# The second block's output projection with all of its products in split fp32r

### What is the reference?

```python
GDN_WIDTH = 512; MLA_WIDTH = 1024; LRU_WIDTH = 512

def hybrid_layer(x, ...):
    h = rmsnorm(x, norm_gain)
    proj = h @ w_in
    ...
    o_a = rmsnorm(o_a, gdn_out_norm).reshape(B, S, GDN_WIDTH).astype(dt) * jax.nn.silu(gz)
    ...
    o_b = causal_block_attention(qf.transpose(0, 2, 1, 3), kf.transpose(0, 2, 1, 3),
                                 vm.transpose(0, 2, 1, 3)).astype(dt) * jax.nn.silu(mz)
    ...
    o_c = rg_lru(u, ...).astype(dt) * jax.nn.silu(lz)

    mixed = jnp.concatenate([o_a, o_b, o_c], axis=-1)
    return x + mixed @ w_out
```

### Which lines change?

The direct half of `wo2` becomes a group of split chunks of its own, `wo2a`. The fp32 inputs `oc` and `oa` are split too: ScalarE writes their high parts (`oc_hi`, `oa_hi`) into free regions, VectorE writes the rests in place. TensorE does the new half of tiles 0 and 1 first, then finishes both tiles, then goes on tile by tile. `follow_half` makes ScalarE split the next chunk when a new half is complete. The direct ring no longer carries `wo2`. The diff, with the hunks for the host's arrays cut:

```diff
--- before.py
+++ after.py
@@ -170,11 +170,11 @@
     per = {"pa": 2, "ph": 2, "qr": 2, "qn": 2, "kn": 2, "vv": 2}
     for job in psum_plan():
         g, l, n = job[0], job[1], job[-1]
+        if g == "wo2":
+            split += [("wo2a", l, m) for m in {0: (0, 1), 1: ()}.get(n, (n,))]
         if g in SPLIT:
             split.append(job)
-        if g == "wo2":
-            direct.append((job, job))
-        elif g in per and n % per[g] == 0:
+        if g in per and n % per[g] == 0:
             direct.append((job, (g, l, n + per[g] - 1)))
     return split, direct
 
@@ -183,6 +183,7 @@
 
     at = {job: n for n, job in enumerate(psum_plan())}
     split, direct = weight_chunks()
+    at.update({("wo2a", l, j): at["wo2", l, 0 if j == 1 else j] - (0.03 if j == 1 else 0.05) for l in range(DEPTH) for j in range(KT)})
     todo = [(-9, "layer", 0), (-7, "transforms", 0), (-6, "bias rows", 0)]
     todo += [(at[split[n - 4]] + 0.1 if n >= 4 else -10 if n < 2 else -8, "split", n) for n in range(len(split))]
     for n in range(len(direct)):
@@ -217,6 +218,7 @@
     "exp_rest": (DEPTH,), "beta_decay": (DEPTH,), "egb": (DEPTH, H), "dexp": (DEPTH, NT), "qg": (DEPTH, H),
     "XT0": (DEPTH, NT), "Mt": (DEPTH, NT), "Mt_next": (DEPTH, LV - 2, NT), "state0": (DEPTH,), "on_sq": (DEPTH, H),
     "cq_sq": (DEPTH, 5), "cq_norm": (DEPTH, 3), "ckv_norm": (DEPTH, 2), "qr_rot": (DEPTH, 4), "qr_sb": (DEPTH, 4),
+    "oc_hi": (DEPTH, 4), "oc_rest": (DEPTH, 4), "oa_hi": (DEPTH, 4), "oa_rest": (DEPTH, 4), "wo2_half": (DEPTH, KT),
     "kr_hi": (DEPTH,), "kr_lo": (DEPTH,), "qr_hi": (DEPTH, MH), "qr_lo": (DEPTH, MH), "mmax": (DEPTH, MH, NT), "mp": (DEPTH, MH, NT), "mixed": (DEPTH, 12),
 }
 
@@ -356,7 +358,11 @@
         lu, lr, li, la, lbb = (view(rb, n, 4, S) for n in ("lt", "XT", "X", "qg", "at"))
         lw = arena[:, rb["spare"]:rb["spare"] + 512].rearrange("p (g j c) -> p g j c", g=2, j=4)
         row_q, row_k = rs[0:H, :], arena[0:H, rb["Mt"] + 2 * S:rb["Mt"] + 3 * S]
+        oa_rest = typed("oa_rest", rb["oa"], 4 * S).rearrange("p (h s) -> p h s", h=4)
+        oc_rest = typed("oc_rest", rb["oc"], 4 * S).rearrange("p (h s) -> p h s", h=4)
         kr_parts = typed("kr_parts", rb["mq"], 3 * S).rearrange("p (n s) -> p n s", n=3)
+        oc_hi = typed("oc_hi", rb["v"], 4 * S).rearrange("p (h s) -> p h s", h=4)
+        oa_hi = typed("oa_hi", rb["X"], 4 * S).rearrange("p (h s) -> p h s", h=4)
         qr_parts = typed("qr_parts", rb["Pm"], MH * S).rearrange("p (h s) -> p h s", h=MH)
         rows = typed("rows", rb["spare"], 3 * S)[0:PAIR, :].rearrange("p (n s) -> p n s", n=3)
         rows_all = rows
@@ -1019,16 +1025,34 @@
                         mvalues(h - 1)
                 mvalues(MH - 1)
                 tile("mz", MH - 1)
-                share = [(oc[:, j, :], ("lz_used", l, 3)) for j in range(4)] + \
-                        [(oa[:, j, :], ("mixed", l, j)) for j in range(4)]
-                for j in range(KT):
+                own = [(oc_hi[:, j, :], oc_rest[:, j, :], ("oc_hi", l, j), ("oc_rest", l, j)) for j in range(4)] + \
+                      [(oa_hi[:, j, :], oa_rest[:, j, :], ("oa_hi", l, j), ("oa_rest", l, j)) for j in range(4)]
+
+                def own_half(j):
+
                     ps = take("wo2", l, j)
-                    w = direct_w(("wo2", l, j), KT)
-                    for k, (src, wait) in enumerate(share):
+                    n = SPLIT_AT["wo2a", l, j]
+                    hi, lo = (part[:, n % 2, :].rearrange("p (k n) -> p k n", k=KT) for part in (w_hi, w_lo))
+                    pe.wait_ge(hi_done, n + 1)
+                    for k, (part, rest, part_made, rest_made) in enumerate(own):
                         if j == 0:
-                            pe.wait_ge(*after(*wait))
-                        mm(ps[:, 0:S], w[:, 0, k, :], src, start=k == 0, stop=False)
-                    split_tile("wo2", l, j, parts=None if j else f"V{l}", ps=ps)
+                            pe.wait_ge(*after(*part_made))
+                        mm(ps[:, 0:S], hi[:, k, :].bitcast(F32R), part.bitcast(F32R), start=k == 0, stop=False)
+                    pe.wait_ge(lo_done, n + 1)
+                    for k, (part, rest, part_made, rest_made) in enumerate(own):
+                        mm(ps[:, 0:S], lo[:, k, :].bitcast(F32R), part.bitcast(F32R), start=False, stop=False)
+                    for k, (part, rest, part_made, rest_made) in enumerate(own):
+                        if j == 0:
+                            pe.wait_ge(*after(*rest_made))
+                        ins = mm(ps[:, 0:S], hi[:, k, :].bitcast(F32R), rest.bitcast(F32R), start=False, stop=False)
+                    ins.then_inc(up("wo2_half", l, j), 1)
+                    return ps
+
+                begun = own_half(0), own_half(1)
+                split_tile("wo2", l, 0, parts=f"V{l}", ps=begun[0])
+                split_tile("wo2", l, 1, ps=begun[1])
+                for j in range(2, KT):
+                    split_tile("wo2", l, j, ps=own_half(j))
             column_sums(("ss", "F"), [(hs["F"][:, 0, :], ("sq_acc", 1))])
 
 
@@ -1051,8 +1075,18 @@
                 f = KT * width(split[n])
                 a(w_hi[:, n % 2, 0:f].bitcast(F32R), wraw[:, n % 2, 0:f], ACT.Copy).then_inc(hi_done, 1)
 
+            def follow_half(l, j):
+
+                act.wait_ge(*after("wo2_half", l, j))
+                if SPLIT_AT["wo2a", l, j] + 2 < len(split):
+                    split_weights(SPLIT_AT["wo2a", l, j] + 2)
+
             def await_split(*job):
 
+                if job[0] == "wo2":
+                    l, j = job[1:]
+                    for m in {0: (1,), 1: ()}.get(j, (j,)):
+                        follow_half(l, m)
                 act.wait_ge(*full(*job))
                 if SPLIT_AT[job] + 2 < len(split):
                     split_weights(SPLIT_AT[job] + 2)
@@ -1060,6 +1094,8 @@
             def parts_hi(ph, src, wait):
 
                 for k in range(KT):
+                    if ph[0] == "V" and k == 4:
+                        follow_half(int(ph[1]), 0)
                     act.wait_ge(*wait(k))
                     a(h_hi[:, k, :].bitcast(F32R), src[:, k, :], ACT.Copy).then_inc(up("h_hi", PARTS[ph], k), 1)
 
@@ -1497,9 +1533,16 @@
                     mkeep(h, i)
                     if i == 0 and h:
                         keep_values(h - 1)
+                    if 8 <= n < 12:
+                        act.wait_ge(*after("qr_lo", l, MH - 1))
+                        a(oc_hi[:, n - 8, :].bitcast(F32R), oc[:, n - 8, :], ACT.Copy).then_inc(up("oc_hi", l, n - 8), 1)
                 act.wait_ge(*read("gz", l, H - 1))
                 a(zg[:, 0:4, :], zg[:, 0:4, :], ACT.Silu).then_inc(up("z_silu", l, 0), 1)
                 a(zm[:, 0:4, :], zm[:, 0:4, :], ACT.Silu).then_inc(up("z_silu", l, 1), 1)
+                act.wait_ge(*full("ms", l, MH - 1, NT - 1))
+                for h in range(4):
+                    act.wait_ge(*after("mixed", l, h))
+                    a(oa_hi[:, h, :].bitcast(F32R), oa[:, h, :], ACT.Copy).then_inc(up("oa_hi", l, h), 1)
                 keep_values(MH - 1)
                 keep(("mz", l, MH - 1), zm[:, MH - 1, :])
                 a(zm[:, 4:8, :], zm[:, 4:8, :], ACT.Silu).then_inc(up("z_silu", l, 2), 1)
@@ -2078,6 +2121,10 @@
                     mweigh(h, i)
                     if n + 2 < len(todo):
                         mlogits(*todo[n + 2])
+                    if 10 <= n < 14:
+                        dve.wait_ge(*after("oc_hi", l, n - 10))
+                        v.tensor_tensor(oc_rest[:, n - 10, :].bitcast(F32R), oc[:, n - 10, :], oc_hi[:, n - 10, :],
+                                        ALU.subtract).then_inc(up("oc_rest", l, n - 10), 1)
                 for j in range(8):
                     dve.wait_ge(*after("z_silu", l, j // 4))
                     if j < 4:
@@ -2086,6 +2133,10 @@
                     else:
                         dve.wait_ge(*read("mo", l, j - 4))
                         v.tensor_tensor(ob[:, j - 4, :], ob[:, j - 4, :], zm[:, j - 4, :], ALU.mult).then_inc(up("mixed", l, j), 1)
+                for j in range(4):
+                    dve.wait_ge(*after("oa_hi", l, j))
+                    v.tensor_tensor(oa_rest[:, j, :].bitcast(F32R), oa[:, j, :], oa_hi[:, j, :],
+                                    ALU.subtract).then_inc(up("oa_rest", l, j), 1)
                 dve.wait_ge(*after("z_silu", l, 2))
                 for j in range(4, MH):
                     dve.wait_ge(*read("mo", l, j))
@@ -2108,7 +2159,7 @@
...
-                for ph, src, job in ((f"M{l}", PA, ("wo", l, 0)), (f"V{l}", ob, ("wo2", l, 0))):
+                for ph, src, job in ((f"M{l}", PA, ("wo", l, 0)), (f"V{l}", ob, ("wo2a", l, 0))):
                     starts[SPLIT_AT[job] + 2] = ph, src
...
```

(8 more changed lines are left out.)

### What did one profiled run look like?

The page is one execution under the profiler, slowest core; times in us unless marked ns, Lnnn a source line. Parts: engine busy times, 40 slices in busy tenths (PEclk is TensorE's granted clock), DMA queues, the critical chain, the costliest instruction groups (busy, mean ns, idle before and its releaser), DMA issues.

```text
span 2295.8 us, 24781 instructions
## 1 busy us (share of the span) xinstructions
PE 2155.7 (94%) x9408; PEld 1542.6 (67%) x9408; DVE 1309.1 (57%) x1932; ACT 886.7 (39%) x1394; POOL 583.9 (25%) x266
## 2 busy tenths in 40 slices
PE   8999999997999999988998998999989899989997
PEld 4777864675777764666766876775567578667754
DVE  4787845537787844547588734342165987244322
ACT  4432354433422354433463224443135533244520
POOL 2333320333233320333332200122233322002230
PEclk8999999998999999998998999999989999999999
DMA  6323321422313321332221012122232200111221
GB/s 220 104 68 100 115 65 46 146 83 83 115 56 101 106 73 47 120 94 85 77 73 46 11 47 74 37 64 104 76 119 77 74 28 19 55 56 47 92 83 55
DMA packets 48012, 180.20 MB, mean 78 GB/s; under 512 B 5522, under 2 KB 6418, under 8 KB 46488
## 3 DMA queue, kind: packets, MB, share of 16 engines
q1 hardware_dynamic: 47800, 178.49, 24.5%
q10 hardware_dynamic: 96, 0.13, 0.0%
HBM read 163.92 MB, written 14.68 MB: 78 GB/s over the span
## 4 chain that ended last, share of the span: by engine, by line
PE 72%; DVE 22%; ACT 3%; issue 2%; DMA 1%; DVEq 0%; ACTq 0%
PE bank L557 12%; PE bank L566 11%; PE bank L571 11%; PE bank L648 5%; PE bank L792 4%; PE bank L1030 4%; PE bank L660 2%; PE bank L1004 2%; PE bank L984 1%; PE bank L667 1%; PE bank L731 1%; PE bank L805 1%; PE bank L745 1%; DVE rs L1536 1%; DVE arena L1684 1%
## 5 line engine op out<-in xcount | busy, mean ns | idle before, releaser
L2143 POOL TENSOR_TENSOR w_lo<-wraw,w_hi 128x1024 fp32r<-128x1024 f32 (+1 forms) x206 | 507.1, 2463 | 1531.7 <-ACT w_hi L1052 1531.7
L1052 ACT ACTIVATE w_hi<-wraw 128x1024 fp32r<-128x1024 f32 (+1 forms) x206 | 216.6, 1052 | 716.9 <-PE bank L571 397.6
L557 PE MATMUL bank<-h_hi,w_hi 128*128 128x512 f32 (+1 forms) x1584 | 420.6, 407 | 11.4 <-ACT w_hi L1052 7.6
L566 PE MATMUL bank<-h_lo,w_hi 128*128 128x512 f32 (+1 forms) x1584 | 395.1, 392 | 0.0
L571 PE MATMUL bank<-h_hi,w_lo 128*128 128x512 f32 x1552 | 383.6, 389 | 0.0
L557 PEld LDWEIGHTS bank<-h_hi,w_hi 128*128 128x128 f32 (+1 forms) x1584 | 295.0, 189 | 116.5 <-issue 51.6
L566 PEld LDWEIGHTS bank<-h_lo,w_hi 128*128 128x128 f32 (+1 forms) x1584 | 299.1, 189 | 65.5
L571 PEld LDWEIGHTS bank<-h_hi,w_lo 128*128 128x128 f32 x1552 | 290.1, 187 | 61.9
L648 PE MATMUL bank<-arena,wdir 128*128 128x512 f32 x256 | 114.3, 598 | 0.0
L1030 PE MATMUL bank<-arena,wdir 128*128 128x512 f32 x256 | 112.4, 592 | 0.0
L2097 DVE TENSOR_TENSOR arena<-arena,bank 128x512 f32<-128x512 f32 x16 | 11.0, 688 | 158.5 <-PE bank L571 155.6
(11 more groups left out here) (333 smaller groups left out, 3190.9 us busy)
## 6 DMA issues: line engine op xcount, KB each, us to landing
wraw<-in_w_split SPq DMA_DIRECT2D x204, 512.0 KB, 3.5
wdir<-in_w_direct SPq DMA_DIRECT2D x60, 512.0 KB, 3.6
x_park<-arena SPq DMA_DIRECT2D x3, 2048.0 KB, 6.2
arena<-x_park SPq DMA_DIRECT2D x3, 2048.0 KB, 7.8
hg_park<-arena SPq DMA_DIRECT2D x2, 2048.0 KB, 9.6
arena<-hg_park SPq DMA_DIRECT2D x2, 2048.0 KB, 8.4
arena<-bias_rows SPq DMA_DIRECT2D x2, 1792.0 KB, 7.4
arena<-in_xT SPq DMA_DIRECT2D x2, 1024.0 KB, 7.4
```

The source lines that it names most:

```text
L557: mm(ps[0:wd, 0:S], hi[:, k, :].bitcast(F32R), h_hi[:, k, :].bitcast(F32R), start=k == 0 and not begun, stop=False)
L566: ins = mm(ps[0:wd, 0:S], hi[:, k, :].bitcast(F32R), h_lo[:, k, :].bitcast(F32R), start=False, stop=bool(parts) and k == KT - 1)
L1052: a(w_hi[:, n % 2, 0:f].bitcast(F32R), wraw[:, n % 2, 0:f], ACT.Copy).then_inc(hi_done, 1)
L2143: nc.gpsimd.tensor_tensor(w_lo[:, n % 2, 0:f].bitcast(F32R), wraw[:, n % 2, 0:f], w_hi[:, n % 2, 0:f], ALU.subtract).then_inc(lo_done, 1)
```

### What were the times without the change?

| | |
|---|---|
| time, median of 3 runs | 2297.8 us (2296.46 to 2298.9) |
| the profiled execution's own time | 2297.87 us |
| its span | 2295.8 us |
| granted TensorE clock, mean | 0.969 |
| TensorE matmuls (PE) busy | 2155.7 us, 94% |
| VectorE (DVE) busy | 1309.1 us, 57% |
| ScalarE (ACT) busy | 886.7 us, 39% |
| GpSimd (POOL) busy | 583.9 us, 25% |
| PE's share of the chain that ended last | 72% |
| DVE's share of it | 22% |

### Did it help?

The kernel needs nearly the same time, 0.48% less.

The changed kernel takes 2286.5 us, the median of four runs (2283.1 to 2288.2), against 2298.2 us before: a ratio of 0.9952, 95% interval 0.9939 to 0.9965. It is faster by 11.7 us, about half of the 22 us that were forecast, and its time lies above the stated range of 2269 to 2284 us. The profiled execution, the longest of the four, took 2288.2 us, its span is 2286.1 us, and the mean granted clock of TensorE is 0.963 where it was 0.969 before. PE is busy for 2148.1 us, 7.6 us less.

What follows compares the result with a forecast made beforehand. The prediction took TensorE to bound the stretch that the change touches. 22.7 us from the tiles plus 1.5 us at the starts minus 2 us in the attention loops made about 22 us less, 2275.5 us, range 2269 to 2284 us.

Steps and rivals of the forecast that it cites:

- The tiles: Second projection: a tile's new half costs 5.45 us in place of 6.87 us, 22.7 us less over 16 tiles in two layers.
- The ring: Slots for the projection's weight chunks: 7.0 us of work in series, a slot every 10.9 us, no steady wait expected.
- The start of a projection: TensorE's wait of up to 1.2 us mostly goes, about 1 us may come at GpSimd's low weights; 1.5 us gained in all.
- feared serial ring: Projection's chunk slots don't overlap: 12.5 us a pair against 12.32 us, 16 tiles lose 2 to 3 us, ending at 2303 us.
- I count 2 us lost: Latent attention's loop: eight added copies and eight subtractions, where TensorE already waits 23.7 us on VectorE, cost 2 us.

### Why was the prediction right about the projection and wrong about the time?

The forecast was 22 us less: 22.7 us from the cheaper half of 16 tiles, 1.5 us from shorter waits at the start of each projection, and 2 us lost in the attention loops. Measured were 11.7 us less, 2286.5 us against 2298.2 us. The two profiled executions differ by 9.7 us: against the forecast the tiles gave 1.6 us less, the starts 0.4 us less, the loops lost 9.5 us more, and 1.0 us more went elsewhere.

**The main cause of the outcome.** The two output projections shrank from 100.6 to 89.5 us each, 22.2 us in all, and the two latent attention loops ahead of them grew from 138.8 and 137.5 us to 144.0 and 143.8 us, 11.5 us in all. The growth is TensorE's clock: 1.2 GHz instead of 2.4 GHz for 23.9 us of each loop, where the kernel before had 13.7 and 10.2 us of it; TensorE's busy time for the same matmuls rose by 10.7 of the 11.5 us. By the records of every run the mean granted clock was 0.962 to 0.969 in eight runs of the changed kernel and 0.967 to 0.971 in 24 runs of the kernel before. Time multiplied by mean clock, an estimate of what a run would take at full clock throughout if TensorE bounded all of it, is 2203.4 us on average for the eight runs and 2225.4 us for the 24 of the kernel before: 22.0 us less, the size of the projections' gain.

**The tiles: right, slightly too large.** The prediction priced the new half of a tile at 5.45 us, as the split half beside it, against 6.87 us for fp32. It measured 1.85 + 1.83 + 1.83 = 5.51 us, and a tile's period fell by 1.32 us instead of 1.42 us: 21.1 us instead of 22.7 us.

**The ring: right.** No steady wait appeared, though the chunks came every 5.5 us: ScalarE's 1.05 us, GpSimd's 2.47 us and the load's 3.5 us overlap TensorE's work on the other slot. The feared serial ring (2303 us) didn't occur.

**The start of a projection: right in kind.** TensorE waited 0.56 us for GpSimd's low weights, where about 1 us was expected; in a second profile of the same kernel it waited 1.7 us at the first projection. Of the 100.6 us before, 8 x 12.32 = 98.6 us were tiles, so 2.0 us were start; of the 89.5 us after, 1.5 us. That is 1.1 us gained in two layers against 1.5 us.

**The step that failed: "I count 2 us lost" in the attention loops.** The two loops came out 11.5 us longer. The prediction looked at how long VectorE keeps TensorE waiting there and left the clock as it was. By waiting, the added operations cost little: TensorE's wait before the fifteenth tile's transposes grew from 1.5 to 2.1 us, once in a loop, and all its waits there by 0.8 us. In the changed kernel's first trace the clock had already fallen at 1451 us, 11 us before the first of them started. So they aren't needed for the loss, which came from the clock. With no part of the change, five tiny operations ahead of each loop (0.57 us) put the first loop of the kernel before at 143.8 us and the kernel at 2306.2 us instead of 2298.0 us; the same operations where they delay nothing left it at 2297.1 us. And the changed kernel, run again unchanged, once took 2274.0 us, with loops of 137.6 and 140.0 us. With the added operations alone the kernel before took 2303.7 us, so they can trigger the loss as a shift can. Time multiplied by mean clock stayed at 2225.1 us with these operations and at 2226.2 us with the shift, against 2225.4 us: what they added was low clock. The Trainium skill (TensorE: Matmul & The Clock Gate, "Part 1: The HAM clock gate") says that the window in which the chip judges TensorE's activity is free-running and doesn't start with the kernel, so that the count of slow matmuls while the clock warms up varies from run to run. The two profiles of the one changed kernel, with 171.5 and 141.4 us at 1.2 GHz in all, agree in that the low-clock time of one program varies; no run here shows the window itself.

The range was wrong for the same reason. It had no term for the clock, while single runs turned out to spread over 2293.3 to 2300.9 us for the kernel before and over 2274.0 to 2288.2 us for the changed one. A second set of four runs of the changed kernel had a median of 2281.6 us, inside the range of 2269 to 2284 us; with a spread this wide, which side of 2284 us four runs fall on is partly luck.

**What stays open.** The changed kernel drew the lower clock more often than the kernel before (0.965 against 0.969 on average), and so did the kernel before with shifted loops (0.966). What makes the arrangement of the kernel before favourable wasn't found: shifting the loops of the changed kernel by 0.57 us didn't help (2287.8 us), and moving the added operations behind the loop gave 2283.2 us, with shorter loops in its profile but projections longer by 4.6 and 1.6 us. In the two first profiles, before and after the change, the first loops started 0.31 us apart and ran alike to 0.02 us from 1438 to 1451 us, where the clock fell in one and not in the other; what set them apart isn't known. Each kernel has one profile, the changed one two; for the other runs only the mean clock is known, not where it was low.

### What carries over to other kernels?

Price a change from rows of a stretch at full clock, and then give every stretch where TensorE has many short gaps a term for the clock of its own: here two such loops moved by 5 to 6 us each with hardly any change of their work. When a time comes out beside the forecast, compare the granted clock and the length of each stage before looking for a wait; time multiplied by mean clock separated the change (22 us) from the clock (about 10 us). A difference of 0.3% in such a kernel needs profiles of several runs, or a shifted copy of the old kernel, before it is put down to the edit.

### What did the runs show of the hardware?

The granted clock is not a function of the program alone. After the same idle gaps of 1.50 and 0.38 us the same transposes and scores ran at 2.4 GHz in one kernel (0.81 us a pair) and at 1.2 GHz in another (1.49 us), and one program had a first loop of 144.0 us in one execution and of 137.6 us in the next.

VectorE and GpSimd slow each other. When VectorE's four extra subtractions fell beside the low weights of a chunk, that chunk took GpSimd 4.59 us; in the changed kernel, with VectorE idle, it took 2.42 us. VectorE's four products that followed, beside this chunk and GpSimd's next operations, took 7.91 us; in the changed kernel, beside those next operations alone, they took 5.84 us, and four products with GpSimd idle took 2.50 us. In the timeline of the kernel with the operations behind the loop:

```profile
1563.21 2.49 DVE L2138 TENSOR_TENSOR oc_rest<-arena,oc_hi 128x512 fp32r<-128x512 f32 x4
1563.37 4.59 POOL L2194 TENSOR_TENSOR w_lo<-wraw,w_hi 128x1024 fp32r<-128x1024 f32 x1 [15.11 <-ACT w_hi L1076]
...
1565.76 7.91 DVE L2143 TENSOR_TENSOR arena<-arena 128x512 f32<-128x512 f32 x4
```

The Trainium skill (SBUF — State Buffer, "SBUF: two separate sides") says that these two engines share a pair of ports, which one operation holds for its whole length; the trace agrees. The subtractions came first and kept their 2.49 us; GpSimd's operation started 2.33 us before they ended, and 2.33 us plus its own 2.42 us is 4.75 us, near the measured 4.59 us.
